# A two-layer decoder step on one core: the order of loads, residual additions, reciprocals, weight splits and square sums at six seams between stages

## What was changed

Samples to output projection: two of the six attention rows (`mixed`) are loaded by SyncE in the samples' stage into a tile of their own, the other four by SyncE in the next stage and no longer by ScalarE; eight of the twelve small loads of the samples' window rows follow them; the first two weight units are split by VectorE and ScalarE in place of VectorE and GpSimd. At the ends of both output projections VectorE adds the last product to the residual ahead of other row work, which moves behind it or to the next stage. In the MLPs' first up step VectorE takes the mean of the squares ahead of the rest, and the reciprocal comes in three pieces in place of two. In the last up step, loads 2 to 6 of the first hidden block move from ScalarE's queue to SyncE's, behind the stores of the step before. At the end of the first MLP's down steps, the splits of the recurrent block's first two weight units come ahead of or between the square sums. The diff, cut to its core:

```diff
@@ -1759,6 +1760,8 @@
         self.kpa = sb("page_keys", [P, DB * NPAGE, PAGE])
+        with nc.sbuf_tensor("early_rows", [P, EARLY_ROWS, SEQ], F32) as self.early_rows:
+            pass
         self.vpa = sb("page_values", [P, DB * NPAGE, P])
@@ -1920,10 +1923,11 @@
                 sp.dma_start(hand.all[:, u, :], a["w_units"][u]).then_inc(hand.unit_in[u], 16)
-            for n, g in enumerate((1, 0)):
-                for x in range(NA + DB // 4 * n, NA + DB // 4 * (n + 1)):
-                    sp.wait_ge(o_out[x % NO], 16 * (x // NO + 1))
-                own.load_b(sp, g)
+            for k in range(EARLY_ROWS):
+                sp.dma_start(smp.early_rows[:, k, :], mixed[k][:, TS:TS + SEQ]).then_inc(early[f"op_mixed_in{k}"], 16)
+            for x in range(NA, NA + DB // 4):
+                sp.wait_ge(o_out[x % NO], 16 * (x // NO + 1))
+            own.load_b(sp, 1)
             for x in range(NO):
@@ -2510,11 +2514,18 @@
+        def arrived(k):
+            return early_rows[:, k, :] if k < EARLY_ROWS else d.out_row(k, 1)[:, rows].bitcast(F32)
 ...
         def _(sp):
-            own.load_b(sp, 2)
+            for k in range(EARLY_ROWS, NK):
+                sp.dma_start(d.out_row(k, 1)[:, rows].bitcast(F32), mixed[k][:, rows]).then_inc(mixed_in[k], 16)
+            for g in (0, 2):
+                own.load_b(sp, g)
             d.load_params(sp)
@@ -2534,8 +2545,6 @@
             nc.gpsimd.memset(d.ones[:, :], 1.0).then_inc(d.ready, 1)
-            d.split_low(pool, HOME_OUT, 0, 0)
-            d.split_low(pool, HOME_OUT, 1, 1)
             pool.wait_ge(shared, 1)
@@ -2545,17 +2554,19 @@
                     mlp.weigh(pool, 0, x)
-                for i in {4: (0, 1), 5: (2,), 6: (3, 4), 7: (5, 6)}.get(n, ()):
+                for i in {3: (0, 1), 4: (2,), 6: (3, 4), 7: (5, 6)}.get(n, ()):
                     mlp.weight_low(pool, 0, i)
 ...
         def _(act):
-            for k in range(NK):
-                act.dma_start(d.out_row(k, 1)[:, rows].bitcast(F32), mixed[k][:, rows]).then_inc(mixed_in[k], 16)
             act.wait_ge(d.ready, 1)
 ...
                 act.wait_ge(mixed_in[k], 16)
-                nc.scalar.activation(d.out_row(k, 0)[:, rows], d.out_row(k, 1)[:, rows].bitcast(F32), ACT.Copy).then_inc(high, 1)
+                nc.scalar.activation(d.out_row(k, 0)[:, rows], arrived(k), ACT.Copy).then_inc(high, 1)
+                if k == 0:
+                    act.wait_ge(d.w_in[1], 16)
+                    act.wait_ge(d.w_high, 1)
+                    nc.scalar.activation(d.unit(HOME_OUT, 1, 0), d.raw[:, 1, :], ACT.Copy).then_inc(d.w_high, 1)
             act.wait_ge(below, 1)
@@ -2563,27 +2574,27 @@
             for n in range(KD):
-                if n == 4:
+                if n == 3:
                     for i in range(3):
                         mlp.weight_high(act, 0, i)
-                if n == KD - 1:
-                    act.wait_ge(d.made, n)
+                if n == KD - 2:
+                    act.wait_ge(d.made, n + 1)
                     for i in (3, 4):
                         mlp.weight_high(act, 0, i)
+                if n == KD - 1:
                     act.wait_ge(last_read, 2)
 ...
                         mlp.high_of_row(act, 4, kp)
-                    act.wait_ge(last_read, 4)
-                    for kp in range(KP - 1):
-                        mlp.high_of_row(act, 5, kp)
                 act.wait_ge(d.taken[n % 2], n // 2 + 1)
 ...
                     mlp.high_of(act, i, n // 2)
+                if n == KD - 1:
+                    mlp.high_of_row(act, 4, KP - 1)
                 d.square(act, n, 0)
-            mlp.high_of_row(act, 4, KP - 1)
-            mlp.high_of_row(act, 5, KP - 1)
+            for kp in range(KP):
+                mlp.high_of_row(act, 5, kp)
             for i in (5, 6):
@@ -2617,13 +2628,14 @@
                 nc.vector.memset(ps[i][:, NCH - 1, USED[-1]:CH], 0.0).then_inc(cleared, 1)
-            def weights_high(u):
-                dve.wait_ge(d.w_in[u], 16)
-                nc.vector.tensor_copy(d.unit(HOME_OUT, u, 0), d.raw[:, u, :]).then_inc(d.w_high, 1)
+            def weights_low(u):
+                dve.wait_ge(d.w_high, u + 1)
+                nc.vector.tensor_tensor(d.unit(HOME_OUT, u, 1), d.raw[:, u, :], d.unit(HOME_OUT, u, 0).bitcast(F32), ALU.subtract
+                                        ).then_inc(d.w_low, 1)
 ...
                 dve.wait_ge(high, k + 1)
-                nc.vector.tensor_tensor(d.out_row(k, 1)[:, rows], d.out_row(k, 1)[:, rows].bitcast(F32), d.out_row(k, 0)[:, rows].bitcast(F32), ALU.subtract).then_inc(low, 1)
+                nc.vector.tensor_tensor(d.out_row(k, 1)[:, rows], arrived(k), d.out_row(k, 0)[:, rows].bitcast(F32), ALU.subtract).then_inc(low, 1)
@@ -2636,9 +2648,12 @@
-            weights_high(0)
-            weights_high(1)
-            for k in range(NK - 1):
+            dve.wait_ge(d.w_in[0], 16)
+            nc.vector.tensor_copy(d.unit(HOME_OUT, 0, 0), d.raw[:, 0, :]).then_inc(d.w_high, 1)
+            weights_low(0)
+            low_of(0)
+            weights_low(1)
+            for k in range(1, NK - 1):
                 low_of(k)
@@ -2667,13 +2682,6 @@
                     d.split_high(dve, HOME_OUT, 0, 1, 1)
-                if n == KD - 1:
-                    dve.wait_ge(last_read, 1)
-                    mlp.fourth(dve, KP - 2)
-                    mlp.low_of(dve, 3, KP - 2)
-                    dve.wait_ge(last_read, 3)
-                    for kp in range(KP - 1):
-                        mlp.low_of_row(dve, 4, kp)
                 dve.wait_ge(d.made, n + 1)
@@ -2689,14 +2697,19 @@
                     mlp.low_of(dve, 2, kp)
+                    if n == KD - 1:
+                        dve.wait_ge(last_read, 1)
+                        mlp.fourth(dve, KP - 2)
+                        mlp.low_of(dve, 3, KP - 2)
+                        d.sum_up(dve, n, 0)
                     if kp != KP - 2:
 ...
                         mlp.low_of(dve, 3, kp)
-                if n:
+                if 0 < n < KD - 1:
                     d.sum_up(dve, n, 0)
-            mlp.low_of_row(dve, 4, KP - 1)
+            dve.wait_ge(last_read, 3)
             for kp in range(KP):
-                mlp.low_of_row(dve, 5, kp)
+                mlp.low_of_row(dve, 4, kp)
         return mlp
@@ -2743,6 +2756,7 @@
         self.rstd_parts = [d.view(AT_RSTD + TS, SEQ), d.view(AT_RSTD, TS)]
+        self.rstd_thirds = [d.view(AT_RSTD + HALF, HALF), d.view(AT_RSTD + TS, HALF - TS), d.view(AT_RSTD, TS)]
         self.where = {"c22": (5, 1), "c11": (0, 1), "c21": (4, 1), "s3": (3, 1), "s4": (6, 1),
@@ -3021,6 +3035,10 @@
                 load_even(n + 2)
+            if n == UPS - 1:
+                for i in range(2, NPROD):
+                    sp.wait_ge(m.up_made, NPROD * n + (0, 0, 2, 2, 3, 3, 4)[i])
+                    load_hidden(sp, 0, i)
             early_stores(n)
@@ -3049,6 +3067,8 @@
+        for kp in range(2):
+            m.low_of(pool, 6, kp)
         for n in range(UPS):
@@ -3076,21 +3096,19 @@
                     m.hidden_low(pool, b + 1, r)
-            elif y is None and k > 1:
-                for o in (2 * k - 4, 2 * k - 3):
+            elif y is None and k == LAST_STEP:
+                d.split_low(pool, HOME_REC, W_REC, 0)
+                d.sum_up(pool, 2 * k - 2, 1)
+                pool.wait_ge(m.part_made, NPROD * g + 1)
+                d.split_low(pool, HOME_REC, W_REC + 1, 1)
+                d.sum_up(pool, 2 * k - 1, 1)
+            elif y is None and k:
+                for o in (2 * k - 2, 2 * k - 1):
                     if o:
 ...
                     m.low_of_parts(pool, g + 1, x)
-        if y is None:
-            d.split_low(pool, HOME_REC, W_REC, 0)
-            for o in (4, 5):
-                d.sum_up(pool, o, 1)
-            pool.wait_ge(m.part_made, NPROD * (DOWNS - 1) + 1)
-            d.split_low(pool, HOME_REC, W_REC + 1, 1)
-            for o in (6, 7):
-                d.sum_up(pool, o, 1)
@@ -3150,22 +3168,18 @@
                 root(0)
+                copy(n, 2)
             if more:
 ...
             else:
-                for i in range(2, 4):
-                    load_hidden(act, 0, i)
                 for x in range(2):
                     m.high_of_parts(act, 0, x)
-                act.wait_ge(m.up_made, NPROD * n + 3)
-                for i in range(4, 6):
-                    load_hidden(act, 0, i)
-            copy(n, 2)
+                m.hidden_high(act, 0, 0)
+            if n:
+                copy(n, 2)
             if more:
                 m.weight_high(act, n + 1, 3)
-            else:
-                load_hidden(act, 0, 6)
             if n == 0:
@@ -3174,8 +3188,6 @@
                 m.weight_high(act, n + 1, 4)
-            elif n:
-                m.hidden_high(act, 0, 0)
             square(n, 1)
@@ -3199,6 +3211,9 @@
                 d.square(act, o, 1)
+                if o == KD - 4:
+                    unit_high(1)
```

(113 more changed lines are left out.)

## What the kernel has to compute

```python
for layer in range(DEPTH):                      # DEPTH = 2, D_MODEL = 1024
    xpn, xsn = rmsnorm(xp, norm_mix[layer]), rmsnorm(xs, norm_mix[layer])
    if layer % 2 == 0:                          # attention: sparse heads and three windows of dilated heads
        yp, ... = attn_mixer_prompt(xpn, ...)   # ends in einsum('bte,ed->btd', concat(o_a, o_b), w_out)
        ys, ... = attn_mixer_sample(xsn, ...)
    else:                                       # recurrent block: conv, gates, linear scan, w_out
        yp, ... = rec_mixer(xpn, ...)
        ys, ... = rec_mixer(xsn, ...)
    xp, xs = xp + yp, xs + ys
    xp = xp + sq_relu_mlp(rmsnorm(xp, norm_mlp[layer]), mlp_w1[layer], mlp_w2[layer])
    xs = xs + sq_relu_mlp(rmsnorm(xs, norm_mlp[layer]), mlp_w1[layer], mlp_w2[layer])

def sq_relu_mlp(xn, w1, w2):                    # D_FF = 4096
    h = jax.nn.relu(jnp.einsum('btd,df->btf', xn, w1))
    return jnp.einsum('btf,fd->btd', h * h, w2)
```

## The kernel as it stood

| what | value |
|---|---|
| median of three runs | 2592.11 us (2590.67 to 2595.39) |
| the profiled execution | 2595.46 us, span 2593.6 us |
| granted TensorE clock, mean | 0.969 of full speed |
| TensorE matmul busy | 2454.6 us (95%) |
| VectorE, ScalarE, GpSimd busy | 1806.3, 1256.1, 1332.7 us |
| DMA | 360.56 MB, mean 139 GB/s |
| chain that ended last | PE 58%, DVE 6%, ACT 2%, POOL 2%, DMA 1% |

### Its profile

One profiled execution on the slowest core, in us unless ns is written; L12 is line 12 of the kernel. 1 busy time (PEld: TensorE's weight loads), 2 busy tenths in 40 slices (PEclk: granted clock), 3 DMA queues, 4 the chain that ended last, 5 costly groups with the idle time before them and its releaser, 6 DMA issues.

```text
span 2593.6 us, 46703 instructions
## 1 busy us (share of the span) xinstructions
PE 2454.6 (95%) x17442; PEld 2274.9 (88%) x17442; DVE 1806.3 (70%) x2986; ACT 1256.1 (48%) x2318; POOL 1332.7 (51%) x904
## 2 busy tenths in 40 slices
PE   7999999989878999998999989998989999899999
PEld 6667788856668999998999988997989999899999
DVE  5367766436559777776877776566587777687777
ACT  5348884866534455553332343435245555433322
POOL 4114550027334466666777762323336666587775
PEclk9999999989889999999999999999989999999999
DMA  5402322635461344556545312233125455745442
GB/s 152 141 21 82 96 92 93 216 85 151 150 220 33 127 166 166 167 180 235 212 159 180 127 33 85 76 115 136 52 81 166 166 168 173 262 176 188 165 167 102
DMA packets 171513, 360.56 MB, mean 139 GB/s; under 512 B 29621, under 2 KB 69685, under 8 KB 171013
## 3 DMA queue, kind: packets, MB, share of 16 engines
q1 hardware_dynamic: 155290, 309.78, 35.3%
q10 hardware_dynamic: 16000, 47.81, 5.5%
HBM read 251.19 MB, written 127.38 MB: 146 GB/s over the span
## 4 chain that ended last, share of the span: by engine, by line
PE 58%; DVE 6%; issue 2%; ACT 2%; POOL 2%; DMA 1%; SPq 0%; ACTq 0%; DVEq 0%; POOLq 0%
PE d_ps L3311 24%; PE d_ps L3265 23%; PE d_ps L2411 10%; DMA hidden_parts<-plain_tail 1%; PE d_ps L3662 1%; DVE plain_rows L2795 1%; DVE row_parts L2783 1%; POOL plain_tail L2438 1%; POOL row_parts L2957 1%; DVE row_parts L2814 1%; DVE x_t L2678 0%; ACT plain_tail L2432 0%; DVE row_parts L3790 0%; POOL weight_parts L2946 0%; DVE plain_rows L2790 0%
## 5 line engine op out<-in xcount | busy, mean ns | idle before, releaser
L3265 PE MATMUL d_ps<-row_parts,weight_parts 128*128 128x272 f32 x5376 | 686.4, 291 | 19.3 <-DVE row_parts L2814 12.0
L3265 PEld LDWEIGHTS d_ps<-row_parts,weight_parts 128*128 128x128 f32 x5376 | 684.3, 191 | 21.0 <-issue 21.0
L3311 PE MATMUL d_ps<-row_parts,weight_parts 128*128 128x272 f32 x5376 | 680.5, 289 | 22.3 <-POOL row_parts L2957 17.3
L3311 PEld LDWEIGHTS d_ps<-row_parts,weight_parts 128*128 128x128 f32 x5376 | 678.7, 190 | 24.1 <-issue 20.1
L3430 DVE TENSOR_TENSOR x_t<-x_t,d_ps 128x544 f32<-128x544 f32 (+1 forms) x512 | 392.9, 785 | 117.0 <-PE d_ps L3311 114.3
L2411 PE MATMUL d_ps<-row_parts,weight_parts 128*128 128x364 f32 (+1 forms) x1944 | 342.9, 337 | 32.8 <-DVE row_parts L2626 12.1
L2411 PEld LDWEIGHTS d_ps<-row_parts,weight_parts 128*128 128x128 f32 x1944 | 333.7, 193 | 39.1 <-issue 23.3
L2876 POOL TENSOR_TENSOR weight_parts<-unit_raw,weight_parts 128x512 fp32r<-128x512 f32 x124 | 162.0, 1307 | 241.3 <-ACT weight_parts L2872 241.3
L2942 ACT ACTIVATE weight_parts<-unit_raw 128x512 fp32r<-128x512 f32 x128 | 80.2, 627 | 383.2 <-DVE unit_raw L2922 364.9
L2946 POOL TENSOR_TENSOR weight_parts<-unit_raw,weight_parts 128x512 fp32r<-128x512 f32 x128 | 174.4, 1362 | 127.8 <-ACT weight_parts L2942 124.8
L2957 POOL TENSOR_TENSOR row_parts<-row_parts 128x1088 fp32r<-128x1088 f32 x80 | 204.4, 2572 | 29.5 <-ACT row_parts L2952 29.5
(11 more groups left out here) (415 smaller groups left out, 3908.4 us busy)
## 6 DMA issues: line engine op xcount, KB each, us to landing
row_parts<-hidden_parts SPq DMA_DIRECT2D x126, 544.0 KB, 8.3
hidden_parts<-plain_tail SPq DMA_DIRECT2D x224, 272.0 KB, 4.8
unit_raw<-w_units SPq DMA_DIRECT2D x96, 512.0 KB, 4.2
unit_raw<-w_units ACTq DMA_DIRECT2D x62, 512.0 KB, 3.8
hidden_parts<-own_rows SPq DMA_DIRECT2D x64, 272.0 KB, 4.8
unit_raw<-w_in SPq DMA_DIRECT2D x48, 256.0 KB, 2.9
row_parts<-hidden_parts ACTq DMA_DIRECT2D x18, 544.0 KB, 9.0
proj_rows<-rows SPq DMA_DIRECT2D x32, 256.0 KB, 2.0
```

The source lines that it names most:

```text
L3265: last = nc.tensor.matmul(out[:, c, :], m.ring(i, e)[:, P * kp:P * (kp + 1)], m.side(i, f, kp)[:, HC * c:HC * (c + 1)], start=(i in (0, 1, ...
L3311: last = nc.tensor.matmul(out[:, c, :], m.part_slot(g, i, e)[:, P * q:P * (q + 1)], m.hidden_row(b, i, f)[:, at:at + HC], start=(i in (0, ...
```

## On the chip

New time over old: 0.9893, so faster.

The changed kernel takes 2568.02 us (median of four runs, 2564.07 to 2570.55); the kernel before, on the same chip, 2593.75 us (2590.67 to 2603.64). The ratio is 0.9893, with a 95% interval of 0.9862 to 0.9924: 25.7 us less. The two profiled executions lie further apart, 2564.07 against 2595.46 us, and so do their spans: 2562.3 against 2593.6 us, 31.3 us. What follows divides up these 31.3 us. Between runs, the stages up to the last matmul of the samples, in which the change alters only a few loads, moved the most, from 731.7 to 741.2 us; the experiments are therefore read from that matmul on, or stretch by stretch.

What follows compares the result with a forecast made beforehand. TensorE, busy for 95% of the span, was taken as the bound. Gains of 14 + 9 + 6 + 2 + 7 + 3 = 41 us, less 5 us handed back, gave 2556 us, 36 us less; range 2545 to 2572 us.

Steps and rivals of the forecast that it cites:

- Samples to output projection: Border into the output projection: of a 12.1 us wait only the last 4 us can go; 3 us gained.
- the hand-back: Over the whole kernel: moved row work and closer-packed DMA traffic give back 5 us of the 41 us gained.
- five waits: TensorE's idle times at the stage borders, 17.3 + 12.1 + 12.0 + 7.3 + 7.2 = 55.9 us, all touched by the change.
- the residual first: Ends of both output projections: VectorE adds the last product first, next rows come 5.5 and 4 us earlier; 9 us.
- the mean first: Mean of squares at the head of VectorE's list recovers 6 of its 7.3 us wait.
- the tail of the sums: The wait that follows the mean of squares, for the last of the sums, shrinks by 2 us.
- Up to down: Both MLPs: the store ScalarE's copy waits for lands some 7 us earlier, later loads hand a little back; 14 us.
- Down to recurrent: First weight unit is split while the last down step still runs: 6 us, and 1 more on the second unit.
- the forecast's way to a slower kernel: Hidden loads land late, TensorE waits 15 us or more per MLP, moved low parts delay up steps; 2600 us.

## Looking back

### Why the prediction was right about the side and the range, and 12 us off in the time

The forecast was 2556 us (2545 to 2572), 36 us less than before; measured were 2568.02 us, 25.7 us less; the two traces lie 31.3 us apart. The main cause of the gain is the one it named: waits of TensorE at the borders between stages went away because work that TensorE needs was put ahead of work that it does not. With the old order put back in the two openings of the MLPs' up steps (residual, mean of squares and reciprocals) the trace behind the samples was 10.4 us longer, with the loads of the hidden block back on ScalarE's queue 10.9 us, and with the old order at the border to the recurrent block 12.9 us. These three sum to 34.2 us against 31.0 us between the traces before and after; the excess of 3.2 us is of the size by which untouched stretches moved between traces (up to 2.8 us each). The fourth border, from the samples to the output projection, gained nothing on balance; its edit was not put back by itself.

**Where it failed: the hand-back, and a missing term.** It took the idle time of five waits as 55.9 us, expected 41 us of it back, and took off 5 us for what would be handed back. The five waits did fall by 41.4 us, to 14.5. But TensorE's idle time as a whole fell by 17.9 us only: new idle time outweighs what else went by 23.5 us, where the forecast had 5. The largest pieces are 11.9 us at one gather in the MLPs' second up step and some 12 us at the down steps' matmuls. Against this stands a gain that the forecast ruled out when it said that the change can only shorten idle time: the same matmuls ran 13.4 us faster. The two errors, 18.5 us too little handed back and 13.4 us of faster matmuls left out, nearly cancel, and that the time fell into the range is in this measure luck: with 23.5 us handed back and nothing else changed, the same sum would have given some 2575 us, outside it. Behind the long waits TensorE ran at a lower granted clock, on average over the stretch between the two levels of 1.2 and 2.4 GHz (0.82 of full speed before in the first opening, 0.96 after). These are the second and third product of the first up step, before and after:

```profile
833.38 8.75 PE L3265 MATMUL d_ps<-row_parts,weight_parts 128*128 128x272 f32 x48 [7.58 <-DVE row_parts L2814]
```

```profile
826.87 6.26 PE L3277 MATMUL d_ps<-row_parts,weight_parts 128*128 128x272 f32 x48 [0.85 <-issue]
```

The 48 matmuls took 8.75 us behind the long wait and 6.26 us behind the short one. This agrees with the Trainium skill, "TensorE: Matmul & The Clock Gate", section "What's actually happening", by which the throttled state is the default and activity releases it.

**The openings (17 us forecast for the residual first, the mean first and the tail of the sums together).** The mechanism is right: measured from the first up product, the second one starts 6.7 us earlier in the first MLP (forecast 5.5) and 3.5 us earlier in the second (forecast 4). The wait for the mean of squares gave back 3.0 of its 7.3 us, where 6 were forecast. In the first MLP the seventh product began at 861.2 us before and at about 846 now (two products of 3.05 us behind 840.01). Then TensorE met a new wait that the forecast did not see. These are TensorE and VectorE there, after the change:

```profile
849.24 6.25 PE L3277 MATMUL d_ps<-row_parts,weight_parts 128*128 128x272 f32 x48
850.44 3.54 DVE L3394 RECIPROCAL plain_tail<-plain_tail 128x544 f32<-128x544 f32 x1
854.72 3.56 DVE L3394 RECIPROCAL plain_tail<-plain_tail 128x480 f32<-128x480 f32 x2
861.85 18.33 PE L3277 MATMUL d_ps<-row_parts,weight_parts 128*128 128x272 f32 x130 [6.36 <-DVE plain_tail L3348]
```

Before the change, the second step started so late that the reciprocals were done by then. Now TensorE arrives while VectorE is still at 3.5 + 3.6 us of reciprocals, with scalings between them, and waits 6.4 us in the first MLP and 5.5 us in the second. With plain copies in place of the reciprocals, the up steps took 5.3 and 5.2 us less. With only the gather moved ahead of the reciprocals the wait went on to ScalarE's copy, 8.0 us long at most, and the up steps took 4.4 us more in all. So the chain of mean, root, reciprocal and scaling bounds the second up step, and not one misplaced operation. The net gain of the openings and the up steps behind them was 10.4 us.

**Up to down (14 us forecast, 7 in each MLP).** Right in kind and over-sized: each border is 5.0 us shorter, and with the loads put back on ScalarE's queue the stretches grew by 4.8 us each. The forecast had the store that ScalarE's copy waits for land some 7 us earlier. Measured against the end of the last up product, the copy starts 4.3 us earlier in the first MLP and 4.2 us in the second. It lands earlier because the loads are issued behind it: with three 544 KB transfers ahead of the stores, on the same queue, the copy came 4.0 us later (1.4 us of it a later issue of the store) and the down stretches grew by 4.2 and 3.5 us. The DMA engines are full there, 412 GB/s and a share of 1.03 in these 10 us after the change:

```profile
1163.00:1173.00 10.00, 10.00 (x82) 1.00 1.03 412
```

The forecast let later loads hand "a little" back; what came are small waits in the first down products. In the first MLP TensorE waits 0.31 + 1.17 + 1.44 + 1.86 + 0.94 us, where one wait of 0.88 us followed the long one before. The first two are for VectorE; each of the last three ends within 0.2 us after GpSimd ends the low part of a hidden row. That they would grow to 15 us or more in each MLP, the forecast's way to a slower kernel, did not happen: they are 5.7 and 6.1 us.

**Down to recurrent (7 us forecast).** Under-sized: the border took 41.05 us and takes 29.77, while the down steps ahead of it are 2.9 us longer, where row and square work now stands beside the additions. With the order put back the border took 41.05 us again, the 63 matmuls behind it 1.5 us more, and these down steps 1.5 us less; where the other 1.4 us come from is open. The 11.3 us at the border are 8.2 us of waits and 3.0 us of slow matmuls.

**Samples to output projection (3 us forecast).** Measured at 2.6 us, but nothing of it arrived: the first up product starts at 822.86 us, and before at 822.65. GpSimd's low parts of the first MLP's weights now come one unit earlier, at 792.11 us. A VectorE group beside them took 3.37 us, where it took 1.36 us before with GpSimd idle, and a weight unit was split 1.8 us too late for TensorE. This wait stands in all six traces with the early low parts, and in neither of the two without; that the low parts alone are its cause was not tried by itself. Behind it the last 108 matmuls ran at 183 ns each in place of 169 (19.79 us, and 54.82 us for 324 before), but in two of the six traces, with the same instructions up to there, they took 18.3 us: these 1.5 us come and go between executions. On VectorE and GpSimd side by side, the Trainium skill, "SBUF — State Buffer", section "SBUF: two separate sides", says that the two share one pair of ports; when VectorE's instruction has two SBUF inputs and GpSimd's reads SBUF, the one that starts first has the pair for its whole instruction, and the other is blocked. The 3.37 us against 1.36 us fit this.

These rows are of the output projection, VectorE's group before and then GpSimd, VectorE and TensorE after the change:

```profile
795.74 1.36 DVE L2814 TENSOR_TENSOR row_parts<-plain_rows,row_parts 128x544 fp32r<-128x544 f32 x2
```

```profile
792.11 3.52 POOL L2890 TENSOR_TENSOR weight_parts<-plain_tail,weight_parts 128x512 fp32r<-128x512 f32 x2
...
792.84 3.37 DVE L2828 TENSOR_TENSOR row_parts<-plain_rows,row_parts 128x544 fp32r<-128x544 f32 x2
...
803.23 19.79 PE L2415 MATMUL d_ps<-row_parts,weight_parts 128*128 128x364 f32 x108 [1.77 <-POOL weight_parts L2405]
```

The times of the profiled pair lie 31.4 us apart and the medians 25.7, because the profiled execution of the changed kernel was the fastest of its four (2564.07 us, 4.0 below the median) and that of the kernel before 1.7 us above its median. Not settled is why executions of one kernel differ by this much; the granted clock of the four was 0.980, 0.980, 0.977 and 0.976, the lower two in those that took 2570.5 us.

### What to carry to other kernels

Price a wait of TensorE at its length and the slower matmuls behind it, read from rows of the same trace; then follow TensorE to the point at which it will arrive earlier, and ask whether the other engines' chain is done by that time. Here the borders gave back a part, one of them all, a few products later, since VectorE, ScalarE and GpSimd no longer had the wait in which to catch up. Issue a small transfer that someone waits for ahead of large ones that are needed later.

### What the runs showed of the hardware that was not expected

- Short waits mostly left the clock alone: with 0.31 to 1.86 us between the first down products it was granted at 1.00 throughout the border, while one wait of 8.55 us there went with 0.92 of full speed, and 51.24 us for 384 matmuls in place of 49.94. Not always: behind a wait of 1.8 us in the output projection 108 matmuls took 19.8 us in four traces and 18.3 in two, with the same instructions up to there, and 63 matmuls took 12.27 us behind a wait of 2.52 us and 10.73 behind 1.43.
- The stages of attention and samples, the same in all kernels but for a few loads, took 731.7 to 741.2 us from run to run, with 677.1 to 686.7 us of matmuls: a spread as wide as the gain of one border.
- Moving three 544 KB transfers from behind seven stores to ahead of them, on one queue, delayed the work that hung on one of the stores by 4.0 us, 1.4 us of it by the later issue of that store.
- A reciprocal of 128x544 f32 on VectorE took 3.54 us, where an addition of the same shape took 0.72 us.
